# Holding back the last 14 weight transfers of a one-layer encoder kernel until an earlier one has landed

## The chip, the cores and the metric

The kernel runs as one program on the 8 cores of one Trainium2 chip. Each core computes the output rows of its own 64 tokens, out of 512, and no core sends anything to another. Every core reads all weights from memory for itself. Each core has TensorE (matmuls), VectorE, ScalarE, GpSimd and SyncE, and 16 DMA engines that carry every transfer it asks for. The metric is the device time of the slowest core in microseconds (us), lower is better.

## What is computed

One layer of a hybrid block and a final norm, all in float32, on x of 512 tokens by 1024:

```python
h = rms_norm(x, attn_norm)
q, k, v, f_logit, u, cv, cb, cc, g = split(h @ w_in)
y_a = forgetting_attention(q, k, v, f_logit, b_f) @ w_proj_attn   # 8 heads of 64, causal
y_b = multiscale_pool(u, pool_w, pool_scale) @ w_proj_pool
y_c = short_gated_conv(cv, cb, cc, conv_w) @ w_proj_conv
gates = sigmoid(g + b_gate)                                      # three gates
x = x + (gates[0] * y_a + gates[1] * y_b + gates[2] * y_c) @ w_out
h = rms_norm(x, ffn_norm)
a, b = split(h @ w_gate_up)                                      # 2816 hidden channels
x = x + (silu(a) * b) @ w_down
out = rms_norm(x, final_norm)
```

The weights are most of the 75.7 MB that a core moves. The rows of a core are few, so each weight is used for few columns of work.

## The kernel before

**Slots.** All weights come in pieces of up to 1 MB, called slots or items: 128 partitions by 2048 float32. `slot_plan` lists them in the order in which they are used, 71 in all, numbered n = 0 to 70: v, q and cb, u, gate0, cv and cc, k, gate1, gate2, the three projections, out, then the feed-forward part. That part is cut into three chunks of hidden channels: a0, b0, a1, b1, a2, b2, each of four items (n = 36 to 59; those of a2 and b2 are 768 KB, the others 1 MB), and then `down`, 11 items of 1 MB (n = 60 to 70). They go into 12 places of a ring in SBUF, and from the middle of the program on into four more places, `late_hi` and `late_lo`, where x stood before. `slot_places` says which item's place each one takes.

**SyncE's queue.** All loads are issued by SyncE, in the order of the plan, in one loop (L387 to L397). Before an item beyond the twelfth it waits with `slot_free(n)` until the item that had the place has been used. Item 69 goes as two transfers of 512 KB, and item 70 as three, of 512, 384 and 128 KB (`LAST_PIECES`), so that the last matmuls can start on a part. A transfer is spread over the 16 DMA engines, and its semaphore is full, at 16, when each of the 16 has landed its share. `landing(n)` names the semaphore and the value that stand for item n landed whole. Behind the loop stands only the wait for the finished rows and their store (L399, L400).

**TensorE.** In the feed-forward part it takes the items one by one in the same order: L468 for a and b, eight matmuls for each item, and L731 and L740 for `down`. Before an item it waits for `landing(n)`. Between them stand turns of the hidden activations (L675). Behind the last matmul come a square and a sum on ScalarE (L875), a small matmul (L745), a few short steps on VectorE and GpSimd (L1109, L1111, L455, L1115), and the store of the rows.

Of the kernel before, what the change touches and what calls it, by code (L numbers as in the profile page):

```python
# [58 lines left out]
def slot_plan(z):  # L59

    quarter, half = range(z.DB // 4), range(z.DB // 2)
    plan = [("v", i, 4 * z.AW) for i in quarter] + [("qcb", i, 2 * z.D) for i in half]
    plan += [("u", i, 4 * z.AW) for i in quarter] + [("gate0", i, 2 * z.D) for i in half]
    plan += [("cvcc", i, 2 * z.D) for i in half] + [("k", i, 4 * z.AW) for i in quarter]
    plan += [(what, i, 2 * z.D) for what in ("gate1", "gate2") for i in half]
    plan += [(f"proj{b}", i, 2 * z.D) for b in (1, 2, 0) for i in range(z.WB // 2)]
    plan += [("out", i, 2 * z.D) for i in range(z.DB // 2)]
    for c, w in enumerate(z.CHUNKS):
        plan += [(f"{side}{c}", i, 4 * w) for side in ("a", "b") for i in range(z.DB // 2)]
    plan += [("down", i, 2 * z.D) for i in range(z.FHH // P)]  # L70
    return plan


def last_cuts(z):
# [14 lines left out]
def slot_places(z):  # L89

    plan = slot_plan(z)
    last_k = max(n for n, (what, _, _) in enumerate(plan) if what == "k")
    had = [0] * (SLOTS + len(LATE_SLOTS))
    places, handed = [], 0
    late = [(SLOTS + n, ("k", block)) for n, (_, _, block) in enumerate(LATE_SLOTS)]
    for n in range(len(plan)):  # L100
        if n < SLOTS:
            slot, after = n, None
        elif handed > last_k and late:
            slot, after = late.pop(0)
        else:
            slot, after = places[handed][0], ("item", handed)
            handed += 1
        had[slot] += 1
        places.append((slot, had[slot], after))
    return places  # L110
# [22 lines left out]
def hybrid_rows(nc, z, dram):  # L133
    S, D, T, WIN, H, HD = z.S, z.D, z.T, z.WIN, z.H, z.HD
    TB, DB, WB, HALF, AW = z.TB, z.DB, z.WB, z.HALF, z.AW
    PLAN = slot_plan(z)
    INDEX = {(what, i): n for n, (what, i, _) in enumerate(PLAN)}
    PLACES = slot_places(z)
    EARLY, LATE = early_columns(z), late_columns(z)
# [8 lines left out]
    with ExitStack() as ctx:  # L148
# [14 lines left out]
        def keep(name, cols, dt=F32):  # L163
            return place(name, region(cols), cols, dt)

        ring = keep("ring", SLOTS * SLOT)
        table = keep("table", sum(n for _, n in TABLE.values()))
        early, late, w_f_raw, bias_f, pool_w = (
            table[:, at:at + n] for at, n in (TABLE[name] for name in ("early", "late", "w_f", "b_forget", "pool_w")))
# [92 lines left out]
        def slot_cols(what, i, at, n):  # L262
            s = PLACES[INDEX[what, i]][0]
            if s >= SLOTS:
                return late_slots[s - SLOTS][:, at:at + n]
            return ring[:, s * SLOT + at:s * SLOT + at + n]


        BLOCKS = [("v", k, V_ATTN + k) for k in range(DB)] + [("u", k, None) for k in range(DB)]
        BLOCKS += [("cvcc", k, None) for k in range(2 * DB)] + [("k", k, V_ATTN + k) for k in range(DB)]  # L270
        FIRST_BLOCK = {what: [w for w, _, _ in BLOCKS].index(what) for what in SPLIT_WEIGHTS}

        def split_cols(b):
# [9 lines left out]
        def landing(n):  # L283

            slot, had, _ = PLACES[n]
            return landed[slot], 16 * (had - (slot == PLACES[0][0]))
# [9 lines left out]
        def freed(n):  # L296

            what, i, _ = PLAN[n]
            if what in SPLIT_WEIGHTS:
                return w_lo_ready, FIRST_BLOCK[what] + 4 * (i + 1)  # L300
            return slot_used, sum(p[0] not in SPLIT_WEIGHTS for p in PLAN[:n + 1])

        def slot_free(n):

            kind, value = PLACES[n][2]
            return freed(value) if kind == "item" else (w_used, FIRST_BLOCK["k"] + value)

        def finished(what):

            if what in SPLIT_WEIGHTS:  # L310
                return w_used, max(b for b, block_b in enumerate(BLOCKS) if block_b[0] == what) + 1
            return freed(max(n for n, p in enumerate(PLAN) if p[0] == what))


        LAST = len(PLAN) - 1
# [62 lines left out]
        @block.sync  # L378
        def _(sp):
            sp.dma_start(x_all[:, 0:N_VECS + 2 * S], dram["x_first"]).then_inc(x_in[0], 16)  # L380
            sp.dma_start(slot_cols("v", 0, 0, 2 * AW), dram["v"][0, :, 0:2 * AW]).then_inc(first_in[0], 16)
            sp.dma_start(x_t[:, 2 * S:4 * S], dram["x_second"]).then_inc(x_in[2], 16)
            sp.dma_start(slot_cols("v", 0, 2 * AW, 2 * AW), dram["v"][0, :, 2 * AW:4 * AW]).then_inc(first_in[2], 16)
            sp.dma_start(x_t[:, 4 * S:DB * S], dram["x_rest"]).then_inc(x_in[4], 16)
            sp.dma_start(table[:], dram["table"]).then_inc(table_in, 16)
            sp.dma_start(x_win[0:WIN, :], dram["x_win"]).then_inc(win_in, 16)
            for n, (what, i, cols) in enumerate(PLAN):  # L387
                if n == 0:
                    continue
                if n >= SLOTS:  # L390

                    sp.wait_ge(*slot_free(n))
                pieces = LAST_PIECES.get(n, ((landing(n)[0], 0, cols),))
                for done, at, width in pieces:
                    sp.dma_start(slot_cols(what, i, at, width), dram[what][i, :, at:at + width]).then_inc(done, 16)
                if (what, i) == ("qcb", 3):
                    sp.dma_start(row_vecs[0:H, :], dram["row_vecs"]).then_inc(row_vecs_in, 16)  # L397

            sp.wait_ge(rows_ready, 1)  # L399
            sp.dma_start(dram["rows"], junk[:, 0:HALF]).then_inc(out_away, 16)  # L400
            sp.wait_ge(out_away, 16)
# [346 lines left out]
        def _(act):  # L748
# [52 lines left out]
            nc.scalar.activation(win_hi[:], win_t[:], ACT.Copy).then_inc(win_hi_ready, 1)  # L801

            act.wait_ge(*finished("v"))
            act.wait_ge(roots, 1)
            for t in range(TB):
# [9 lines left out]
            act.wait_ge(logits_exp, 1)  # L815
            nc.scalar.activation(f_work[:, LN:LN + TB * H], soft, ACT.Ln, bias=1.0).then_inc(logits_ln, 1)
            act.wait_ge(*finished("qcb"))
            nc.scalar.activation(qcb[:], banks[QCB_BANK][:], ACT.Copy).then_inc(qcb_kept, 1)
            round_weights("u", SPLITS, DB)

            act.wait_ge(row_vecs_in, 16)
            nc.scalar.activation(row_hi[0:H, :], row_vecs[0:H, :], ACT.Copy).then_inc(row_hi_ready, 1)
            act.wait_ge(*finished("u"))
            nc.scalar.activation(u_rows[0:WIN, :], banks[U_BANK][0:WIN, :], ACT.Copy).then_inc(u_kept, 1)

# [404 lines left out]
```

## Time and profile before

| | |
|---|---|
| median of the 2 runs timed | 240.1 us (239.75 to 240.46) |
| the profiled execution's own time | 239.41 us |
| its span on the slowest core (core 2) | 237.6 us |
| spans of the 8 cores | 233.9 to 237.6 us |
| bytes moved by the core | 75.69 MB, mean 319 GB/s |
| TensorE busy | 196.9 us (83%) |
| VectorE, ScalarE, GpSimd busy | 28%, 27%, 9% |

The span is the time from the first to the last instruction of a core; the time of the execution is 1.8 us longer than the longest span. The share of TensorE is an average over two parts with different limits, and its busy time is modelled, so it says little by itself. The rows that tell them apart are the rate and busy share of the DMA engines in each slice of the span, and what ended TensorE's idle time before each group of matmuls.

### The profile page before, as it was taken

The numbers are of one execution on the slowest core, as the hardware profiler recorded it, in microseconds if no ns is written. First come the engines' busy times: TensorE is split into PE (matmuls) and PEld (weight loads), VectorE is DVE, ScalarE is ACT, GpSimd is POOL, SyncE is SP. The second block draws the span as 40 slices with busy tenths as digits, with TensorE's granted clock in tenths as the row PEclk, the third lists the DMA queues.
The fourth block names the chain that finished last, engine by engine and source line by source line (L and its number), as shares of the span: only waits on it lengthen the run. The fifth ranks groups of instructions, "written<-read, shape, count | busy, mean of one in ns | idle before, by whom it ended". The sixth has DMA issues, their size and how long they took to land.

```text
span 237.6 us, 2415 instructions; the slowest of 8 cores (233.9 to 237.6 us)
## 1 busy us (share of the span) xinstructions
PE 196.9 (83%) x969; PEld 99.2 (42%) x969; DVE 65.6 (28%) x126; ACT 63.4 (27%) x106; POOL 21.7 (9%) x33
## 2 busy tenths in 40 slices
PE   0199999999999999999999898996767666666691
PEld 0178588355466888534353224331112122111220
DVE  0483154588179420408404302010001001000002
ACT  3384713966289220026060002300101001000001
POOL 7109960000000000000000000000000000000000
PEclk9999999999999999999999999999999999999998
DMA  5999999999999999999999999999999999999931
GB/s 140 319 290 370 332 332 350 343 342 345 335 350 335 348 338 331 339 306 346 341 331 339 334 345 339 353 327 350 325 352 326 318 357 343 348 341 332 282 121 44
DMA packets 11642, 75.69 MB, mean 319 GB/s; under 512 B 1304, under 2 KB 1432, under 8 KB 3824
## 3 DMA queue, kind: packets, MB, share of 16 engines
q1 hardware_dynamic: 11632, 75.55, 94.6%
q8 instruction: 7, 0.11, 0.2%
q14 instruction: 3, 0.02, 0.0%
HBM read 75.28 MB, written 0.26 MB: 318 GB/s over the span
## 4 chain that ended last, share of the span: by engine, by line
PE 55%; issue 37%; DMA 3%; DVE 2%; ACT 0%; POOLq 0%; POOL 0%; SPq 0%; DVEq 0%
PE bank L468 19%; PE bank L478 9%; PE bank L482 6%; PE bank L483 6%; DMA ring<-in_v 3%; PE bank L481 3%; PE bank L480 3%; PE bank L632 2%; PE bank L651 1%; PE bank L663 1%; PE bank L499 1%; PE bank L675 1%; PE bank L586 1%; PE bank L601 0%; PE bank L579 0%
## 5 line engine op out<-in xcount | busy, mean ns | idle before, releaser
L468 PE MATMUL bank<-ring,h_t 128*64 128x512 f32 (+1 forms) x160 | 33.4, 557 | 8.8 <-DMA ring<-in_b 6.3
L468 PE MATMUL bank<-ring,win_t 128*64 128x512 f32 x128 | 28.3, 595 | 0.0
L468 PEld LDWEIGHTS bank<-ring,h_t 128*64 128x64 f32 x160 | 10.5, 136 | 30.3 <-issue 14.7
L478 PE MATMUL bank<-w_hi,x_hi 128*128 128x512 f32 x32 | 14.2, 442 | 10.8 <-DVE w_lo L903 10.8
L901 DVE TENSOR_TENSOR w_lo<-ring,w_hi 128x512 fp32r<-128x512 f32 x24 | 16.0, 691 | 8.5 <-ACT w_hi L770 8.4
L731 PE MATMUL bank<-ring,hidden_t 128*64 128x512 f32 x52 | 12.9, 604 | 5.5 <-DMA ring<-in_down 4.6
L903 DVE SCALAR_TENSOR_TENSOR w_lo<-ring,x_all,w_hi 128x512 fp32r<-128x512 f32 x16 | 11.8, 753 | 20.1 <-ACT w_hi L770 20.0
L1103 DVE SCALAR_TENSOR_TENSOR hidden<-bank,stat,silu 128x512 f32<-128x512 f32 (+1 forms) x3 | 2.1, 706 | 52.8 <-PE bank L468 52.8
L468 PEld LDWEIGHTS bank<-ring,win_t 128*64 128x64 f32 x128 | 8.8, 137 | 17.1 <-issue 17.1
L770 ACT ACTIVATE w_hi<-ring 128x512 fp32r<-128x512 f32 x24 | 14.5, 634 | 2.3 <-PE bank L483 1.5
L770 ACT ACTIVATE w_hi<-ring,x_all 128x512 fp32r<-128x512 f32 x16 | 11.3, 718 | 11.7 <-PE bank L481 7.5
L858 ACT ACTIVATE hidden_t<-bank 128x512 f32<-128x512 f32 (+1 forms) x3 | 1.7, 562 | 46.3 <-PE bank L675 46.3
L482 PE MATMUL bank<-w_hi,x_lo 128*128 128x512 f32 x32 | 13.7, 427 | 0.0
L483 PE MATMUL bank<-w_lo,x_hi 128*128 128x512 f32 x32 | 13.5, 421 | 0.0
L478 PE MATMUL bank<-x_hi,w_hi 128*128 128x512 f32 x32 | 12.4, 389 | 0.0
L480 PE MATMUL bank<-x_lo,w_hi 128*128 128x512 f32 x32 | 12.4, 389 | 0.0
L481 PE MATMUL bank<-x_hi,w_lo 128*128 128x512 f32 x32 | 12.4, 389 | 0.0
L429 POOL TENSOR_TENSOR squares_sum<-squares_sum,junk 128x512 f32<-128x512 f32 x8 | 11.2, 1398 | 11.6 <-ACT junk L777 10.6
L478 PEld LDWEIGHTS bank<-w_hi,x_hi 128*128 128x128 f32 x32 | 6.7, 209 | 13.0 <-issue 11.6
L453 POOL TENSOR_TENSOR stat<-stat 128x1 f32<-128x1 f32 x1 | 0.6, 555 | 109.3 <-DVE stat L1094 109.3
L1109 DVE TENSOR_TENSOR x_gained<-bank,final_gain 128x512 f32<-128x512 f32 x1 | 0.7, 692 | 33.1 <-ACT junk L875 33.1
L478 PE MATMUL bank<-w_hi,win_hi 128*80 128x512 f32 x24 | 9.5, 397 | 0.0
(178 smaller groups left out, 244.5 us busy)
## 6 DMA issues: line engine op xcount, KB each, us to landing
ring<-in_gate SPq DMA_DIRECT2D x12, 1024.0 KB, 27.3
ring<-in_a SPq DMA_DIRECT2D x6, 1024.0 KB, 28.4
ring<-in_b SPq DMA_DIRECT2D x6, 1024.0 KB, 29.4
ring<-in_down SPq DMA_DIRECT2D x5, 1024.0 KB, 31.0
ring<-in_qcb SPq DMA_DIRECT2D x4, 1024.0 KB, 21.7
ring<-in_cvcc SPq DMA_DIRECT2D x4, 1024.0 KB, 24.2
ring<-in_proj SPq DMA_DIRECT2D x4, 1024.0 KB, 28.3
ring<-in_a SPq DMA_DIRECT2D x4, 768.0 KB, 33.5
```

The source lines that it names most:

```text
L429: nc.gpsimd.tensor_tensor(squares_sum[:], squares_sum[:], junk[:, k % 2 * S:(k % 2 + 1) * S], ALU.add).then_inc(x_added, 1)
L468: mm = nc.tensor.matmul(banks[bank][half_rows(a), 0:width], lhs(k), slot_cols(what, k // 2, (k % 2 * 2 + a) * width, width), start=k == 0 ...
L478: nc.tensor.matmul(out, r_hi, c_hi, start=k == 0, stop=False)
L480: nc.tensor.matmul(out, r_hi, c_lo, start=False, stop=False)
L481: return nc.tensor.matmul(out, r_lo, c_hi, start=False, stop=k == DB - 1)
L482: nc.tensor.matmul(out, r_lo, c_hi, start=False, stop=False)
L483: return nc.tensor.matmul(out, r_hi, c_lo, start=False, stop=k == DB - 1)
L632: nc.tensor.matmul(banks[SCORE_BANK[i]][:], q_diag[:, i * P:(i + 1) * P], k_t[:, i * S:(i + 1) * S], start=True, stop=False)
L731: mm = nc.tensor.matmul(banks[DOWN_BANK][half_rows(a), :], hidden_t[:, (2 * j + m) * T:(2 * j + m + 1) * T], slot_cols("down", j, m * D + ...
L770: nc.scalar.activation(w_hi[:, split_place(b)], split_cols(b), ACT.Copy, scale=1.0 if gains is None else vecs[:, gains:gains + 1]).then_in ...
L901: nc.vector.tensor_tensor(w_lo[:, at], split_cols(b), hi, ALU.subtract).then_inc(w_lo_ready, 1)
L903: nc.vector.scalar_tensor_tensor(out=w_lo[:, at], in0=split_cols(b), scalar=vecs[:, gains:gains + 1], in1=hi, op0=ALU.mult, op1=ALU.subtra ...
```

## The change

In SyncE's loop, an item n with n > 56, so each of n = 57 to 70, now also waits until item n - 3 has landed whole. These are the last three items of b2 and the 11 of `down`. The wait for a free place stays, and the order of all instructions on all engines is what it was. The pieces of item 69 are issued together behind one such wait (on item 66), and those of item 70 behind another (on item 67). No piece of the items 68 to 70 is waited for by SyncE.

```diff
+PACED, AHEAD = 14, 3
...
+        def all_in(n):
+
+            return landing(n)
...
                 if n >= SLOTS:

                     sp.wait_ge(*slot_free(n))
+                if n > LAST - PACED:
+
+                    sp.wait_ge(*all_in(n - AHEAD))
                 pieces = LAST_PIECES.get(n, ((landing(n)[0], 0, cols),))
                 for done, at, width in pieces:
                     sp.dma_start(slot_cols(what, i, at, width), dram[what][i, :, at:at + width]).then_inc(done, 16)
```

## Rows read from the trace of the kernel before

**Rows 1.** The page's head and its 40 slices: TensorE, DMA share, rate

```profile
span 237.6 us, 2415 instructions; the slowest of 8 cores (233.9 to 237.6 us)
...
PE   0199999999999999999999898996767666666691
...
DMA  5999999999999999999999999999999999999931
GB/s 140 319 290 370 332 332 350 343 342 345 335 350 335 348 338 331 339 306 346 341 331 339 334 345 339 353 327 350 325 352 326 318 357 343 348 341 332 282 121 44
```

**Rows 2.** Stretches of core 2: start:end, length, busy us (instructions) by engine, clock, DMA share, GB/s

```profile
12.00:30.00 18.00, 18.00 (x78) 13.25 (x77) 8.15 (x12) 12.15 (x21) 11.21 (x9) 1.00 1.00 330
30.00:180.00 150.00, 141.14 (x721) 73.23 (x721) 52.09 (x106) 43.79 (x73) 4.17 (x6) 1.00 1.00 339
```

**Rows 3.** Timeline, core 2: start us, us, what [idle before <-what ended it]

```profile
185.77 1.51 PE L468 MATMUL bank<-ring,h_t 128*64 128x384 f32 x8 [0.68 <-DMA ring<-in_a]
188.56 1.51 PE L468 MATMUL bank<-ring,h_t 128*64 128x384 f32 x8 [1.28 <-DMA ring<-in_a]
190.42 1.51 PE L468 MATMUL bank<-ring,h_t 128*64 128x384 f32 x8 [0.34 <-DMA ring<-in_b]
...
210.32 1.94 PE L731 MATMUL bank<-late_lo,hidden_t 128*64 128x512 f32 x8 [1.33 <-DMA late_lo<-in_down]
213.08 1.94 PE L731 MATMUL bank<-late_hi,hidden_t 128*64 128x512 f32 x8 [0.82 <-DMA late_hi<-in_down]
216.42 1.94 PE L731 MATMUL bank<-late_lo,hidden_t 128*64 128x512 f32 x8 [1.40 <-DMA late_lo<-in_down]
...
222.59 1.94 PE L731 MATMUL bank<-ring,hidden_t 128*64 128x512 f32 x8 [1.34 <-DMA ring<-in_down]
...
230.28 1.08 PE L731 MATMUL bank<-ring,hidden_t 128*64 128x512 f32 x4 [0.32 <-DMA ring<-in_down]
...
231.16 1.06 PE L740 MATMUL bank<-ring,hidden_t 128*64 128x384 f32 x8
```

**Rows 4.** SyncE's issues in the timeline of core 2, from b2's second item on

```profile
164.17 2.60 SPq L395 DMA_DIRECT2D ring<-in_b  x1
...
188.14 22.77 SPq L395 DMA_DIRECT2D ring<-in_down  x8
```

**Rows 5.** DMA issues of the page and of the answer on DMA: count, size, median us to landing

```profile
ring<-in_down SPq DMA_DIRECT2D x5, 1024.0 KB, 31.0
...
ring<-in_b SPq DMA_DIRECT2D x4, 768.0 KB, 28.8
...
x_all<-in_x_first SPq DMA_DIRECT2D x1, 528.0 KB, 4.3
...
rows<-junk SPq DMA_DIRECT2D x1, 256.0 KB, 2.2
```

**Rows 6.** One issue of SyncE with room in its queue, from its timeline

```profile
102.18 0.33 SPq L395 DMA_DIRECT2D ring<-in_out  x1
```

**Rows 7.** Stretches at the end of core 2, columns as in rows 2

```profile
185.50:231.20 45.70, 30.64 (x141) 9.51 (x143) 0.62 (x1) 1.67 (x3) 0.00 (x0) 1.00 0.92 308
...
225.00:228.00 3.00, 2.21 (x11) 0.80 (x12) 0.00 (x0) 0.49 (x1) 0.00 (x0) 1.00 0.81 292
228.00:231.20 3.20, 2.81 (x14) 0.50 (x12) 0.00 (x0) 0.00 (x0) 0.00 (x0) 1.00 0.07 29
228.60:230.60 2.00, 1.61 (x8) 0.42 (x8) 0.00 (x0) 0.00 (x0) 0.00 (x0) 1.00 0.06 25
```

**Rows 8.** The answer on cores: span and mean granted clock

```profile
core 2: 237.6 us, clock 0.995
core 3: 235.4 us, clock 0.994
core 4: 237.1 us, clock 0.990
```

**Rows 9.** Stretches at the end of core 4, columns as in rows 2

```profile
222.00:225.00 3.00, 3.00 (x8) 0.60 (x4) 0.00 (x0) 0.00 (x0) 0.00 (x0) 0.50 0.97 326
225.00:228.00 3.00, 2.42 (x13) 1.01 (x13) 0.00 (x0) 0.49 (x1) 0.00 (x0) 0.93 0.82 285
228.00:231.20 3.20, 3.20 (x18) 1.12 (x16) 0.00 (x0) 0.00 (x0) 0.00 (x0) 1.00 0.03 12
```

**Rows 10.** Timeline of core 4, columns as in rows 3

```profile
217.89 1.94 PE L731 MATMUL bank<-ring,hidden_t 128*64 128x512 f32 x8 [1.25 <-DMA ring<-in_down]
221.78 3.51 PE L731 MATMUL bank<-ring,hidden_t 128*64 128x512 f32 x8 [1.95 <-DMA ring<-in_down]
```

## The prediction, made before the changed kernel was run

> **What bounds the kernel now.** The slices come first [rows 1]. From the second to the 38th slice the DMA engines are busy to nine tenths or more and move some 340 GB/s, whatever TensorE does; the longer view gives a DMA share of 1.00 and 339 GB/s from 30 to 180 us [rows 2]. TensorE is full only in the first two thirds. In the last third, the feed-forward part, it has six to seven tenths. The timeline says what it waits for there [rows 3]: one item of `down` takes it 1.94 us and the next begins 2.8 to 3.3 us later, and each idle gap of 0.8 to 1.4 us was ended by the landing of that item. So this part goes at the pace of the weights, and an item counts from when it is whole. The last one is whole at about 231 us, its last matmuls run from 231.16 us, and the rest, to 237.6 us, is a tail that no load touches.
>
> **How the loads are asked for.** Before, SyncE issues far ahead. The second item of b2 (n = 57) was issued at 164.17 us, and one issue took 2.60 us [rows 4] where one with room in the queue took 0.33 us [rows 6]: SyncE was held by a full queue, not by the program. Items of `down` landed 31.0 us after their issue, those of b2 28.8 us [rows 5], which at some 3.1 us an item is nine or ten items in flight.
>
> **How uneven the 16 engines are.** In the last stretches of core 2 [rows 7] the share is 0.81 from 225 to 228 us, 0.07 from 228 to 231.2 us, and 0.06 in the 2 us inside it: one engine of 16 alone, at 25 GB/s. In engine time, 0.19 x 3.0 + 0.93 x 3.2 = 3.5 us per engine was unused before the last landing. I call this the mean lead of the engines over the slowest. The slow one has its own queue of bytes, which no other can take over, and it sets every whole landing.
>
> **The change, step by step.**
>
> *Issues of n = 57 to 70.* The new wait always binds. Item 54, the third of a2, is whole when its matmuls start, at 185.77 us [rows 3], so n = 57 is issued near 185.9 us rather than 164.17. Item 67 is used at 222.59 us, so n = 70 is issued near 222.7 us, where before all eight transfers from 188.14 us on were out by 210.9 us [rows 4]. Behind the waiting SyncE stand only later loads and the store of the rows at 235.06 us, and nothing else on its engine. The queue will have drained, so an issue costs 0.33 us instead of 2.5, in an engine that nobody waits for: 0.
>
> *Cover of the slowest engine.* At each issue two items are still under way. For the first ones they are of 768 KB, and the starts at 185.77 and 190.42 us say that two take 4.65 us; two of `down` take 6.1 us (210.32 to 216.42). Against this stands what a transfer needs before its bytes flow. No row before shows a load asked for with two in flight, so I bound it: the 256 KB store landed 2.2 us after its issue, and 0.77 us of that is bytes at 339 GB/s, which leaves 1.4 us; the first load, 528 KB beside others, took 4.3 us less 1.6 us of bytes, which leaves 2.7 us [rows 2, 5]. With 0.33 us of issue that is 1.8 to 3.0 us. The slowest engine thus has 1.6 to 2.9 us of its own bytes left at the tightest refill: it never runs dry. 0 us, and the value to doubt first.
>
> *The engines ahead.* One with the mean lead of 3.5 us has 4.65 - 3.5 = 1.15 us of work left when n = 57 is issued, and idles 0.6 to 1.9 us, once; after that its lead is small enough for the 6.1 us of two `down` items to cover it. These idle times cost nothing by themselves, since nobody waits for an engine that is ahead. They do help the slow one a little. Alone it had 25 GB/s, beside the others 339 / 16 = 21.2, a ratio of 1.18, so 0.6 to 1.9 us of idle others are worth 0.1 to 0.3 us to it. But the others finish later by what they idled, so at the end it has that much less time alone and gives the same back. Sum: 0.
>
> *TensorE and the tail.* Landings come when they came, so the gaps of 0.8 to 1.4 us stay, and the tail of 6.4 us too.
>
> The sum against the profiled execution is 239.41 + 0 = 239.4 us. The median of the runs shown lies 0.7 us above that execution, so **240.1 us** is the forecast. The unknowns around zero are -0.3 us (the help is not given back) and +1.1 us: with the engines in step and shallow queues early on, 12 to 30 us, the rate was 330 GB/s rather than 339 [rows 2], and 13.9 MB are paced (11 items of 1 MB and three of 768 KB), 42.1 instead of 41.0 us. Its own range, with the 0.4 us by which runs differ, is 239.4 to 241.4 us.
>
> **Rivals.**
>
> *A, the engines share one pool (faster).* If what the engines ahead don't take goes to the slow one in full, all 16 finish together, and the mean lead of 3.5 us comes off core 2. For it: the 1.18 above. The Trainium skill (HBM Reference, Specifications) has the two cores of a memory domain share its bandwidth, about 358 GB/s each, where a core alone gets about 425; by that rule bytes that are held back are free for whoever asks, and the gain would be the whole 3.5 us. The 25 GB/s row agrees in direction, but it is only a fifth faster. Against it: 1.9 us of idle engines cannot move 3.5 us of work, and the slowest of 8 cores counts. Core 4 ended at 237.1 us [rows 8] though its transfers had nearly stopped by 228 us (share 0.03 after it [rows 9]), since TensorE's clock fell. With core 4 as it is the gain is 0.5 us; without any such core it is 3.5 us at most: 236.6 to 239.6 us, likeliest 239.
>
> *B, the refills run dry (slower).* With three items out instead of ten, each refill exposes some of the start of a transfer, on the slowest engine too. It decides from the point where issue and start together exceed the cover, 4.65 us in b2 and 6.1 us in `down`; my bounds are 1.8 to 3.0 us. For it: the start under full load is shown by no row, and 14 refills multiply it. A refill that exposes 0.1 us costs 1.4 us, one that exposes 0.4 us 5.6 us: 241.5 to 245.7 us.
>
> *C, a gap in arrivals slows TensorE's clock (slower, small).* On core 4 one item of `down` came late, TensorE stood for 1.95 us, and the next eight matmuls took 3.51 us instead of 1.94 [rows 10] at a granted clock of 0.50, which is 1.2 GHz [rows 9]. If the drain at 185 us makes such a gap on the slowest core, or leaves one near the end, that is 1.6 to 1.8 us: 241.8 us. Against it: the slow engine sees no gap, and TensorE goes by that one.
>
> That the change does nothing is excluded: without the wait each issue stood over 14 us before the landing it now waits for.
>
> **How the numbers follow.** No change, within its range: 0.70. A: 0.12, of which a sixth is more than 2% below. B: 0.12, half of it above 2%. C: 0.06, within 2%. About 2% (4.8 us) is what a measurement of this kernel can tell from no change. Faster by over 2% is 0.02, since even the whole lead is only 3.5 us; slower by over 2% is 0.06; within 2% is 0.92. The range that holds 8 in 10 takes the main case, C and the near half of A and B: 238.2 to 242.0 us.
>
> **What the profile of the changed kernel would show.** SyncE's issue of the second b2 item near 186 us, 0.33 us long, and a median time to landing of 7 to 9.5 us for the items of `down` instead of 31.0. A dip of the DMA share between 186 and 190 us to 0.6 to 0.9, and no second one. Matmuls of `down` still 3.1 us apart, the last load whole at 230.5 to 231.5 us on the slowest core, with one engine alone for less than the 3.2 us of before. If A is right, the share in the last 3 us before the last landing is near 1 and that landing comes 2 to 3 us earlier. If B is right, the share stays below 0.97 from 190 to 225 us, where it is now about 1.00, and the matmuls of `down` stand 3.3 us or more apart. The forecast is wrong if the start of a transfer under load takes over 4 us, or if the slow engine is slow because of the deep queue itself, since it would then speed up.

## The result, and the profile after

The changed kernel takes 240.06 us in the median of 43 runs, the kernel before 238.98 us in 42 runs beside them. The ratio is 1.0038 with a 95% interval of 1.0021 to 1.0054: slower by 0.4%, about 0.9 us. In some executions of either kernel the cores of one die take several us longer at a lower clock; the ratios and their intervals, here and below, leave those out, and any run more than 1.5% above the fastest of its kernel, while the medians hold every run. The two runs that the forecast had started from, with a median of 240.1 us, were on the high side; the forecast of "no change" is a ratio of 1.000, and that lies outside the interval.

The profiled execution of the changed kernel took 238.70 us. Its page, which is that of core 1, with the slices that answer to [rows 1], and one row of its issues:

```profile
span 235.8 us, 2429 instructions; the slowest of 8 cores (234.2 to 236.2 us)
...
PE   0199999999999999999999898999667765666691
...
DMA  6999999999999999999999999999999899999971
GB/s 154 281 324 361 347 331 332 356 329 345 342 349 328 339 353 334 342 345 334 347 332 338 343 329 350 338 331 339 349 330 343 273 288 326 350 345 331 318 271 44
...
ring<-in_down SPq DMA_DIRECT2D x5, 1024.0 KB, 9.1
```

A refill is the moment at which SyncE may ask for a new item again. Two slices near 190 us, at the first refills, have dropped to 273 and 288 GB/s, and the last but one, 121 GB/s before, has 271. So bytes move later there, and at the end the engines stop closer together. An item of `down` now lands 9.1 us after its issue instead of 31.0 [rows 5]. The issue of n = 57 in the timeline of SyncE, on the core with the longest span (core 4), answers to [rows 4]:

```profile
184.54 0.33 SPq L406 DMA_DIRECT2D ring<-in_b  x1
```

It comes 20 us later than before and takes 0.33 us. On core 1 the engines were most uneven in this execution. Its stretches, columns as in [rows 2], from the one before the first refill on:

```profile
182.00:184.00 2.00, 1.51 (x8) 0.48 (x8) 0.00 (x0) 0.00 (x0) 0.00 (x0) 1.00 0.93 332
184.00:186.00 2.00, 1.51 (x8) 0.48 (x8) 0.00 (x0) 0.00 (x0) 0.00 (x0) 1.00 0.59 181
186.00:188.00 2.00, 1.51 (x8) 0.48 (x8) 0.00 (x0) 0.15 (x1) 0.00 (x0) 1.00 0.94 332
188.00:190.00 2.00, 1.53 (x10) 0.50 (x10) 0.00 (x0) 0.43 (x1) 0.00 (x0) 1.00 1.02 295
190.00:192.00 2.00, 1.49 (x8) 0.47 (x8) 0.00 (x0) 0.00 (x0) 0.00 (x0) 1.00 0.97 246
...
200.00:222.00 22.00, 13.81 (x60) 4.14 (x58) 0.00 (x0) 0.00 (x0) 0.00 (x0) 1.00 1.00 341
```

There is a hole at the first refill, a share of 0.59 and 181 GB/s, a dent at 190 us with a share near 1, and from 200 us on full pace at 341 GB/s. What the hole does to TensorE is in the timeline of the same core:

```profile
188.12 1.51 PE L479 MATMUL bank<-ring,h_t 128*64 128x384 f32 x8 [0.31 <-DMA ring<-in_b]
189.98 1.51 PE L479 MATMUL bank<-ring,h_t 128*64 128x384 f32 x8 [0.35 <-DMA ring<-in_b]
193.16 1.51 PE L479 MATMUL bank<-ring,h_t 128*64 128x384 f32 x8 [1.67 <-DMA ring<-in_b]
196.12 1.51 PE L479 MATMUL bank<-ring,h_t 128*64 128x384 f32 x8 [1.46 <-DMA ring<-in_b]
```

These are n = 56 to 59. The first paced item, n = 57, comes 1.86 us behind the one before, earlier than the 2.3 us that an item of 768 KB takes at the common pace. The next two come 3.18 and 2.96 us apart. So the delay is not at the first refill but behind it. A single 1.86 us proves little, as rows 3 have one too; the landings of all cores, in the third batch, show that the last engine does run faster while the others stand.

One execution of each kernel cannot show 0.9 us. The runs can, since each reports the span of every core. The table gives, over the runs that enter the ratios, the mean span of the 8 cores and by how much the slowest core lies above it, with the standard error of each; the execution's time is about 2 us more than the slowest span.

| kernel | runs | mean of the cores, us | slowest above the mean, us |
|---|---|---|---|
| before, beside the first four experiments | 28 | 234.99 +- 0.06 | 1.40 +- 0.09 |
| before, beside the next four | 27 | 234.99 +- 0.06 | 1.26 +- 0.07 |
| the changed kernel, first result | 40 | 235.95 +- 0.08 | 1.90 +- 0.10 |
| the changed kernel again, beside the second row | 12 | 235.54 +- 0.15 | 1.94 +- 0.11 |

Between the second and the last row, which ran on one chip, the mean core is 0.55 us later and the slowest is another 0.7 us further out. The loss is half a delay of all cores and half a wider spread between them, and the metric adds the two. TensorE's clock does not carry it: the mean granted clock of a core is 0.994 in both of these rows, and that of the slowest core 0.995 in the changed kernel and 0.993 before.

### The profile page after: what moved, and what is told of

The parts are those of the page before. It is cut to its first block, busy times and chain, and to the rows that moved or that the text cites. A ratio compares the mean times of both kernels' runs of the same rounds, so it can differ in the third digit from the quotient of the medians.

```text
span 235.8 us, 2429 instructions; the slowest of 8 cores (234.2 to 236.2 us)
## 1 busy us (share of the span) xinstructions
PE 196.1 (83%) x969; PEld 98.8 (42%) x969; DVE 65.6 (28%) x126; ACT 63.5 (27%) x106; POOL 21.7 (9%) x33
## 4 chain that ended last, share of the span: by engine, by line
PE 48%; issue 37%; DMA 5%; POOL 4%; DVE 2%; ACT 1%; SPq 1%; POOLq 0%; DVEq 0%; ACTq 0%
PE bank L479 19%; PE bank L489 7%; DMA x_all<-in_x_rest 5%; POOL squares_sum L440 4%; PE bank L494 4%; PE bank L493 4%; PE bank L492 3%; PE bank L491 3%; PE bank L643 2%; ACT x_hi L766 1%; PE bank L662 1%; PE bank L674 1%; PE bank L686 1%; PE bank L597 1%; PE bank L612 0%
```

## Experiments

The kernels of one batch ran on one chip, beside shared runs of the kernel before; different batches ran on different chips.

### First batch: more items paced, and other depths

```diff
-PACED, AHEAD = 14, 3
+PACED, AHEAD = 34, 3      # p34_a3;  34, 4 and 34, 6 and 14, 2 in the others
```

> Three theories of why the paced kernel is 0.4% (some 0.9 us) slower. S: each refill leaves engines short of bytes for a moment, a cost per paced item. D: the one drain, from ten items in flight to two, costs once. I: engines held in step move bytes a little slower whatever the depth, a cost per paced item. Here 34 items instead of 14 are paced, three ahead. S and I: 0.9 x 34 / 14 = +2.2 us, ratio to before 1.009. D: +0.9 us, ratio 1.004, as with 14.

> 34 items paced, but four ahead, so three items (about 9 us of bytes) stand under way at each refill. S: the shortage is gone or nearly, +0 to +0.5 us, ratio 1.000 to 1.002. I: as with three ahead, +2.2 us, 1.009. D: a drain to three items instead of two, +0 to +0.9 us.

> 34 items paced, six ahead (five under way at a refill). S and D: 1.000. I, if the engines still run closer together than before: up to 1.009, otherwise 1.000.

> 14 items paced, two ahead: one item, 2.3 to 3.1 us of bytes, stands under way at a refill, against 1.8 to 3.0 us of issue and start and a lead of about 1 us. S: 0.5 to 1.5 us lost at each of 14 refills, +7 to +20 us, ratio 1.03 to 1.09. D: +0.9 to +2 us, 1.004 to 1.008. I: +0.9 us, 1.004.

| kernel | median, us (before 238.36) | ratio, 95% interval |
|---|---|---|
| 34 items, three ahead | 238.97 | 1.0026 (0.9999 to 1.0053) |
| 34 items, four ahead | 238.19 | 0.9992 (0.9970 to 1.0014) |
| 34 items, six ahead | 238.12 | 0.9994 (0.9973 to 1.0015) |
| 14 items, two ahead | 246.31 | 1.0335 (1.0300 to 1.0370) |

A cost per paced item of the size of the change's (1.009 with 34 items) is excluded: neither engines in step (I) nor every refill (S as I had put it) costs. With four and six ahead nothing is lost. With three ahead the first interval, up to 1.0053, holds D's 1.004 as well as no cost. Two ahead costs 7.9 us, within S's range and far outside D's and I's: depth decides, and steeply, between two and three. In the profile of two ahead the slowest core's stretch from 190 to 225 us has a share and rate of

```profile
190.00:225.00 35.00, 19.69 (x80) 6.45 (x82) 0.62 (x1) 0.60 (x1) 0.00 (x0) 0.93 0.89 287
```

against 1.00 and 335 GB/s in the kernel before (rows in the next batch): there the engines truly run dry.

### Second batch: which of the 14 items

```diff
-                if n > LAST - PACED:
+                if 56 < n <= 60:      # n57_60;  "if n > 60:" in n61_70
```

> Only n = 57 to 60 are paced, three ahead: the refills that are covered by two items of 768 KB (some 4.6 us), then SyncE asks freely. T1, the slow cases are those tightly covered refills: all of the loss, +0.9 us, ratio 1.004. T2, the engines ahead lose time once, at the first refill: +0.9 us too. T3, the loss comes at the end, where the slowest engine no longer finds the others idle: 0 to +0.3 us, since the end isn't paced and a lead can grow again.

> Only n = 61 to 70 are paced, three ahead, covered by 5.4 to 6.2 us of bytes. T1: 0 to +0.2 us, ratio 1.000 to 1.001. T2: +0.4 to +0.9 us, since this first refill is a little better covered. T3: +0.9 us, 1.004.

> The changed kernel once more, on the chip on which its parts run: +0.9 us, ratio 1.004, if the loss belongs to the kernel; anything from 0 to +0.9 us if it differs from chip to chip, as the lead of 15 engines over the slowest does.

> The kernel before once more, for its trace on this chip: 238 to 239.5 us, and the DMA engines' share in the last stretches, which shows how uneven they are here without pacing.

| kernel | median, us (before 238.36) | ratio, 95% interval |
|---|---|---|
| n = 57 to 60 paced | 239.41 | 1.0052 (1.0021 to 1.0082) |
| n = 61 to 70 paced | 238.74 | 1.0010 (0.9985 to 1.0035) |
| the changed kernel again | 239.42 | 1.0049 (1.0023 to 1.0075) |
| the kernel before, one profiled execution | 238.26 | |

On one chip, the four items that are covered by 768 KB ones carry the whole loss, and the ten behind them none that can be told. T3 (the paced end) falls: with n = 57 to 60 alone the end is not paced at all. T2 (the engines ahead lose time once) stays open here: it gave n = 61 to 70 a ratio of 1.0017 to 1.0038, and the interval reaches 1.0035. The spans say the same: the mean of the cores is 235.65 +- 0.14 us with n = 57 to 60 and 235.07 +- 0.12 with n = 61 to 70, and the slowest lies 1.87 +- 0.19 and 1.47 +- 0.11 us above it. The kernel before shows no hole on this chip (core 1), the kernel with n = 57 to 60 a deep one (core 2); first the two rows of the kernel before, then three of the other:

```profile
184.00:186.00 2.00, 1.51 (x8) 0.48 (x8) 0.00 (x0) 0.00 (x0) 0.00 (x0) 1.00 0.96 323
...
190.00:225.00 35.00, 22.30 (x103) 7.34 (x103) 0.62 (x1) 1.09 (x2) 0.00 (x0) 1.00 1.00 335
```

```profile
186.00:188.00 2.00, 1.26 (x8) 0.48 (x8) 0.00 (x0) 0.00 (x0) 0.00 (x0) 1.00 1.00 310
188.00:190.00 2.00, 1.63 (x10) 0.48 (x8) 0.00 (x0) 0.58 (x1) 0.00 (x0) 1.00 0.59 135
190.00:192.00 2.00, 1.36 (x10) 0.49 (x8) 0.00 (x0) 0.00 (x0) 0.00 (x0) 1.00 1.03 371
```

### Third batch: one wait, and how long a refill takes

```diff
-                if n > LAST - PACED:
+                if n == 57:           # AHEAD = 3, 2 or 1;  p14_a4 is the change with AHEAD = 4
```

> One wait only: n = 57 is asked for when item 54 has landed whole, and all later items freely. L, the loss goes with the lead: the first refill takes the engines' lead away once (some 2 us down to 1 us), and the slowest engine later misses the end at which it is alone and quick: +0.8 us, ratio 1.0035, as with n = 57 to 60. R, each refill with little cover costs for itself: a quarter of it, +0.2 to +0.3 us, 1.001.

> One wait only, n = 57 on item 55, with one item of 768 KB (2.3 us of bytes) under way. If a refill under full load takes 4.0 us from whole landing to flowing bytes (from two ahead for 14 items: +7.9 us, 0.56 us an item, which is half of what a refill lacks beyond its 2.9 us of cover), even the slowest engine stands for 1.7 us: +1.7 to +2.5 us, ratio 1.007 to 1.010. By the prediction's bounds of 1.8 to 3.0 us: 0 to +0.7 us.

> One wait only, n = 57 on item 56: every queue is empty before anything new is asked for, so the loss is the time of a refill itself. At 4.0 us: +4.0 us, ratio 1.017. By the prediction's bounds: +1.8 to +3.0 us, 1.008 to 1.013.

> The change with four ahead instead of three, so 6.9 to 9.2 us of bytes are under way at each refill. Both L and R: 0, ratio 1.000, with the lead over the slowest engine as before, above 1.5 us.

| kernel | median, us (before 238.50) | ratio, 95% interval |
|---|---|---|
| n = 57 alone, three ahead | 238.74 | 1.0003 (0.9982 to 1.0023) |
| n = 57 alone, two ahead | 240.99 | 1.0110 (1.0077 to 1.0143) |
| n = 57 alone, one ahead | 242.80 | 1.0178 (1.0153 to 1.0203) |
| 14 items, four ahead | 238.52 | 0.9992 (0.9976 to 1.0009) |

T2 falls with the first row: the engines ahead lose their time once there too, and it costs nothing that can be told. With the queues empty, one refill costs 4.2 us (0.0178 x 238.5), and the prediction's bounds ended at 3.0; with one item under way it costs 2.6 us, just above the 1.7 to 2.5 us that a refill of 4.0 us gave. The profile of one ahead lets one see the time itself. Stretches of core 0, then SyncE's issue, then TensorE's items:

```profile
186.00:188.00 2.00, 1.65 (x11) 0.48 (x8) 0.00 (x0) 0.00 (x0) 0.00 (x0) 1.00 0.13 52
188.00:189.00 1.00, 0.70 (x6) 0.20 (x4) 0.00 (x0) 0.47 (x1) 0.00 (x0) 1.00 0.02 6
189.00:190.00 1.00, 1.00 (x8) 0.29 (x4) 0.00 (x0) 0.12 (x1) 0.00 (x0) 1.00 0.00 0
190.00:191.00 1.00, 0.30 (x2) 0.00 (x0) 0.00 (x0) 0.00 (x0) 0.00 (x0) 1.00 0.38 47
191.00:192.00 1.00, 0.00 (x0) 0.00 (x0) 0.00 (x0) 0.00 (x0) 0.00 (x0) 1.00 0.58 154
192.00:193.00 1.00, 0.00 (x0) 0.00 (x0) 0.00 (x0) 0.00 (x0) 0.00 (x0) 0.92 1.08 381
193.00:194.00 1.00, 0.00 (x0) 0.00 (x0) 0.00 (x0) 0.00 (x0) 0.00 (x0) 0.50 0.98 289
```

```profile
188.82 1.28 SPq L406 DMA_DIRECT2D ring<-in_b  x3
```

```profile
188.79 1.51 PE L479 MATMUL bank<-ring,h_t 128*64 128x384 f32 x8 [0.30 <-DMA ring<-in_b]
195.09 6.35 PE L479 MATMUL bank<-ring,h_t 128*64 128x384 f32 x24 [4.79 <-DMA ring<-in_b]
```

SyncE issues at 188.82 us, 1.2 us go by with nothing moving, then two slices at 47 and 154 GB/s, and only from 192 us on is the flow full. From one item whole to the next whole it is 6.30 us, where an item of this size takes 2.3: a refill is 4.0 us long. The flow does not start at once in full; it ramps, and the semaphore waits for the engine that lands last. (In the same rows TensorE's granted clock falls to 0.50, the 1.2 GHz level, after its idle stretch: 24 matmuls take 6.35 us where 8 took 1.51 us in the row above. Once it has caught up, the loads set the pace again.)

R, a quarter of the cost with one of the four items, is what n = 57 alone with three ahead agrees with; L expected 1.0035 and lies outside the interval, although most of the lead is gone there as well. The trace holds the landing of each engine's share of each item. From these, as means over the 8 cores of one profiled execution each, the time from item 54 to item 60 on the mean engine and on the last one, that of the last one from item 60 to the first piece of item 70, and the mean lead over the last at items 54 and 60:

| kernel | mean engine 54 to 60 | last engine 54 to 60 | last engine 60 to 70 | lead at 54, at 60 |
|---|---|---|---|---|
| before | 14.98 | 14.94 | 29.45 | 3.0, 2.9 |
| before, on the chip of the second batch | 14.94 | 14.96 | 29.23 | 2.6, 2.6 |
| change with four ahead | 14.99 | 14.73 | 29.30 | 2.3, 2.0 |
| n = 57 alone, three ahead | 15.82 | 14.84 | 29.38 | 2.3, 1.4 |
| the change | 15.55 | 14.93 | 30.31 | 1.6, 1.0 |
| the change again | 15.93 | 14.79 | 29.46 | 2.2, 1.1 |
| n = 57 to 60 | 16.48 | 14.86 | 30.10 | 2.8, 1.1 |

The engines ahead lose 0.6 to 1.5 us in the paced kernels, and from item 54 to 60 the last engine takes 14.7 to 15.0 us with and without it. That sum hides two changes that cancel. The same landings of the last engine, cut more finely (means over the 8 cores of each execution, lowest to highest of the kernels in the row):

| kernels | 55 to 57 | 57 to 60 | 60 to 68 | 68 to the last landing | 36 to the last landing |
|---|---|---|---|---|---|
| two of before; 14 and 34 items, four ahead; 34 items, six ahead | 4.5 to 5.0 | 7.5 to 7.8 | 24.6 to 24.8 | 5.8 to 6.0 | 98.9 to 99.1 |
| the two of the change, n = 57 to 60, the two of the fifth batch | 3.7 to 4.4 | 8.2 to 8.6 | 24.4 to 24.9 | 6.3 to 7.1 | 99.3 to 100.1 |
| n = 52 to 60, the two of 34 items, three ahead | 4.7 to 5.2 | 7.9 to 8.1 | 24.6 | 6.3 to 6.8 | 99.2 to 99.5 |

In the second row the last engine gains 0.8 us in the mean while the others stand: two items of 768 KB take it 3.9 us instead of 4.7, which is 24.9 instead of 20.8 GB/s. It loses the same 0.8 us on the next three items. Behind item 68, where before it is 2.2 to 2.9 us behind the others and then alone, and now 0.7 to 1.2 us, it takes 0.9 us more. From item 55 to the last landing that comes to 0.8 us. In all runs on one chip the mean core is later by 0.55 us with the change and by 0.66 us with n = 57 to 60; the wider spread between the cores comes on top and is not explained by these means. The help also shortens the cover: a refill of 4.0 to 4.2 us stood against 4.65 us in the forecast, and stands against 3.7 to 4.4 us here. From item 55 to 57 that is less than 4.1 us on 32 of the 40 cores of the second row and on 3 of the 40 of the first. n = 57 alone has the short cover too (4.2 us, 8.2 us from 57 to 60, 6.2 us at the end, 99.0 us in total): one such refill is paid by the help.

### Fourth batch: does every thinly covered refill cost?

```diff
-                if n > LAST - PACED:
+                if 51 < n <= 60:      # n52_60;  "if 36 < n <= 51:" in n37_51
...
-                    sp.wait_ge(*all_in(n - AHEAD))
+                    sp.wait_ge(*all_in(n - (4 if n <= 60 else 3)))      # a4_then_a3, n > 56
```

> Only n = 52 to 60 are paced, three ahead: two refills with 5.4 to 6.2 us of cover, then seven with two items of 768 KB, 4.7 us, instead of four. R, each thinly covered refill costs for itself (+1.0 us for four): +1.6 to +1.9 us, ratio 1.007 to 1.008. F, only the first refill after the drain and the few behind it cost, and here the first is better covered: 0 to +0.6 us, as with 34 items.

> Only n = 37 to 51 are paced, three ahead: 15 refills, all covered by two items of 1 MB, 6.2 us, and none thinly. R: 0 to +0.2 us, and the slowest core no further above the mean of the cores than before (1.4 us). If engines in step, or 15 refills of any cover, cost: +0.5 to +1.0 us.

> 34 items paced three ahead, once more, since its first interval (1.000 to 1.005) holds both a cost and none. R, seven thinly covered refills: +1.6 to +1.9 us, 1.007 to 1.008. F: +0.3 to +0.6 us, with the mean of the cores as before and the slowest core some 1.9 us above it instead of 1.4.

> The changed kernel, but n = 57 to 60 wait for the item four back, so that three items of 768 KB or more, 7 us, are under way there, and n = 61 to 70 for three back as in the change. R and F: the cost goes, 0 to +0.2 us, ratio 1.000 to 1.001. If pacing at three ahead costs whatever the cover: +0.7 to +0.9 us, 1.003 to 1.004.

| kernel | median, us (before 238.16) | ratio, 95% interval |
|---|---|---|
| n = 52 to 60 paced | 238.20 | 1.0011 (0.9989 to 1.0033) |
| n = 37 to 51 paced | 238.41 | 1.0015 (0.9991 to 1.0039) |
| 34 items, three ahead, again | 238.40 | 1.0003 (0.9982 to 1.0024) |
| four ahead to n = 60, then three | 238.44 | 1.0002 (0.9977 to 1.0027) |

R falls here: seven thinly covered refills should have cost 1.007, and all three runs of kernels that have them leave it out, two of them ending at 1.0033 or below. F is what is left: thin refills cost only where a well covered one does not stand ahead of them. Its second sign did not come, as the slowest core of the 34 items lies 1.4 us above the mean and not 1.9. The third row of the table above says why they are cheap: there the lead is down to 0.9 to 1.1 us by item 54, the lead hardly changes at n = 57 to 60, and two items cover 4.7 to 5.2 us, more than a refill takes. The interval of n = 37 to 51 holds R's 0 as well as the +0.5 us of its rival. One item more of cover at n = 57 to 60 brings the changed kernel to 1.0002; on another chip than the one where the change measured 1.0049, so that this is a comparison across chips.

### Fifth batch: the lead, or the drain?

```diff
-                if n > LAST - PACED:
+                if n == 48 or 56 < n <= 60:        # one48_n57_60, AHEAD = 3
...
+                if 50 < n <= 60:                   # ramp_n57_60
+                    sp.wait_ge(*all_in(n - max(60 - n, AHEAD)))
```

> n = 57 to 60 paced three ahead as in the change, and before them one wait at n = 48 (on item 45, two items of 1 MB or 6.2 us of cover), which should bring the engines' lead down early at a refill that is well covered; from n = 49 to 56 SyncE asks freely, so the long drain before n = 57 is there again. E, the cost comes from taking away the lead under thin cover: it goes, 0 to +0.3 us, ratio 1.000 to 1.001. Q, it comes from draining a deep queue just before thinly covered refills: it stays, +0.8 to +1.2 us, 1.004 to 1.005.

> n = 57 to 60 paced three ahead as in the change, and before them a ramp: n = 51 waits for the item nine back, 52 for eight back, and so on to 56 for four back, so that the queue comes down by steps and SyncE never stops for long, while the lead is left alone up to n = 57. E: the lead still falls at thinly covered refills, +0.8 to +1.2 us, 1.004 to 1.005. Q: the cost goes, 0 to +0.3 us, 1.000 to 1.001.

The medians were 239.79 and 239.88 us against 239.30 of before, the ratios 1.0011 (0.9990 to 1.0033) and 1.0014 (0.9993 to 1.0035). Neither theory's pair of outcomes came: both intervals hold no change and leave out most of the +0.8 to +1.2 us. The trace says that the first edit did not do its part either: the lead in that kernel was 2.5 us at item 54, as large as without it.

This chip differs from the others, and the times have to be read with that. Three of four cores had a mean granted clock near 0.87 on it, where nearly all have 0.99 on the chips of the first four batches. The page of the first kernel, of such a core:

```profile
span 237.7 us, 2420 instructions; the slowest of 8 cores (235.4 to 237.7 us)
...
PE   0399799999999999999999998989999999999971
...
PEclk9999999999888888888888888888888888888999
```

TensorE is full there up to the last slices, where in [rows 1] it has six to seven tenths, so it does not go at the pace of the loads and a late item costs it less. The cores at full clock do show the loss: their mean span is 234.9 +- 0.1 us before, 235.9 +- 0.3 and 235.7 +- 0.3 us in the two kernels, while the slow-clocked cores go from 236.1 to 236.4 and 236.3 us. In the landings both kernels have the whole pattern of the change (second row of the table). The ramp has no long drain and keeps it, which speaks against Q; and the kernels of the fourth batch, where the lead is taken at a well covered refill, are cheap, which speaks for E. One execution of each and few cores carry this, so it is likely and not settled. Whether the cost differs between chips stays open too: of the kernels with three ahead, the two that showed a clear loss in these batches ran on one chip, and neither was timed beside its version with four ahead.

Waiting for a part of the 16 shares of an item, which would tell the slowest engine's part from the rest, was not tried.

## Why the prediction missed

*What bounds the kernel, how loads are issued, how uneven the engines are:* these held. The loads set the pace in both kernels.

*Issues of n = 57 to 70:* right. The issue came at 184.54 us instead of "near 185.9", took 0.33 us, and time to landing fell to 9.1 us (forecast 7 to 9.5).

*Cover of the slowest engine, "0 us, and the value to doubt first":* this is the step that failed, by mis-sized terms on both sides. I took issue and start from a store and from the first load of the kernel, 1.8 to 3.0 us, and found 1.6 us or more to spare. The runs with n = 57 alone put a refill at 4.0 to 4.2 us. Neither of my rows was a load asked for on a busy chip, and I counted the start of the flow, where the kernel waits for the last engine's share. The prediction's own sign of being wrong, a start under load of over 4 us, was reached. The cover, too, was not 4.65 us: while the others stand, the slowest engine works through its two items in 3.7 to 4.4 us. So nothing is to spare, and the three items behind n = 57 cost it 0.8 us together where I had 0. The same length explains two ahead: if an item is asked for when the one two back is whole, two items take one refill plus one item, so an item loses half of what the refill exceeds its cover by, (4.1 - 2.9) / 2 = 0.6 us, and 14 of them 8 us; 7.9 was measured.

*The engines ahead:* idle once for 0.6 to 1.9 us, helping the slow one by 0.1 to 0.3 us, which is given back at the end. The idle time is there, 0.6 to 1.5 us on the mean engine in the table. The rate of help was right, 24.9 against 20.8 GB/s, a ratio of 1.20 (forecast 1.18). Its size was too small, 0.8 us measured, and so was that of the giving back, 0.9 us behind item 68; that the shorter time alone is all of the 0.9 us is argued, not shown. The two cancel as forecast, and what is left is the 0.8 us of the refills. I also had the lead stay at the 2 or 3 us that two `down` items cover; it falls to 1.1 us, which again is the refill of 4 us.

*TensorE and the tail, 0:* right; from the last landing to the end it is 6.1 to 6.4 us in the mean of the cores, before and after. But the sum treated one core, and the metric is the slowest of eight. Half of the loss is a spread that no sum over one core's rows contains, and where that spread comes from is not shown.

*Rivals.* B named the mechanism, refills that run dry, and its deciding point, issue and start against cover, in the right terms. Its price was too high, 1.4 to 5.6 us where 0.9 was measured, since it let all 14 refills cost, and its chance of 0.12 too low. Its sign in the profile, a DMA share below 0.97 from 190 to 225 us, did not come (1.00 and 341 GB/s in the rows above): it holds for two ahead (0.89 and 287 GB/s) and is too coarse for 0.4%. A is refuted as a gain: the engines end closer together and the kernel is slower. The slow engine did get faster while the others stood, but by a fifth and for two items. In the Trainium skill (HBM Reference, Specifications) the two cores of a memory domain share its bandwidth; no run here tells what the other core of the pair made of the bytes held back. C was seen again, on single cores, in kernels with and without the change, and does not carry the difference: the clock is 0.994 in both kernels on one chip.

The time itself, 240.1 us, is near 240.06 only because the two runs it started from lay above the median of the 42.

## What to carry to other kernels

When a queue of loads is to be kept short, measure one refill first: let the queue run empty once, and take the time from one item whole to the next whole less the item's own time. Keep more bytes under way than that, with a margin, since the slowest of the 16 engines goes through its bytes faster while the others stand; here a refill was 4 us, two items of 2.3 us were just too few and three were free. And where the slowest of several cores counts, a change that leaves the mean alone can still cost by spreading them, so look at the spans of all cores in all runs, not at one profile.

## What was not expected of the hardware

- A refill under load takes 4.0 us from whole to whole (6.30 less 2.3) and ramps: 0, 47, 154, then 381 GB/s in successive microseconds, though the 256 KB store at the end of the kernel lands 2.2 us after its issue [rows 5].
- While the engines ahead stand still the slowest one speeds up by a fifth, 24.9 against 20.8 GB/s, and so its queue covers less time: two items of 768 KB last 3.9 instead of 4.7 us.
- Once the lead is gone it does not come back within ten items (1.1 us at item 60, 1.2 us at item 70 with n = 57 to 60 paced), although in the kernel before it stands at 2.4 us or more from item 36 to item 68.
